# The delta rule on compact 64x64 matrices and quarter tiles, its inverse transposed in blocks by VectorE, the two sequences' stages interleaved

## The edit

The two directions of one tile of tokens become one unit of work (`p` = 0 or 1 in a sequence). All matrices of the inverse are kept compact: 64x64 per head and chunk, 128 partitions by 512 columns for two directions, four heads and two chunks. Every product of a level is made of sixteen matmuls of 64x64 weights and 64 columns, which alternate between the upper and the lower 64 rows and 64 columns of the array. ACT makes one copy of 512 columns per product and unit. The product for the transposed inverse is gone, as is the transpose of the first mask on PE: DVE transposes the whole unit in 32x32 blocks after each addition, which is complete because the inverse has no entries outside such blocks until level 5; level 5 adds to the transpose alone.

U and W read the transposed inverse, with weights or rows of 64. The scaling of keys and values moves from DVE to ACT, as eight activations of 128 columns per tile and direction; the copy of U moves from ACT to DVE. Decays are made for both directions at once. Those of tiles 2 and 3 (the second sequence) are made inside levels 1 and 3 of the first sequence, and their products in levels 2 and 4. The scan of the first sequence is cut into reads and writes, which stand between the products of levels 1 to 4 of the second. A ring of three banks holds the levels' products. The constants shrink by one unit of 512 columns; a clearing of four units on POOL is gone. SP's two waits ahead of the output projection's weights name the new semaphores.

```diff
-    c = np.zeros((P, 12 * U), np.float32)
+    c = np.zeros((P, 11 * U), np.float32)
...
+        QD = [h4(units(a + q)) for a in (42, 26) for q in range(4)]
+        KD = [h4(units(a + q)) for a in (46, 30) for q in range(4)]
+        UV = [h4(units(a + q)) for a in (50, 34) for q in range(4)]
+        KW = [h4(units(a + q)) for a in (54, 38) for q in range(4)]
+        QK, AA = ([both(a) for a in at] for at in ((22, 23, 58, 59), (24, 25, 60, 61)))
+        XX, XT, AL, ZZ = ([both(a), both(a + 1)] for a in (62, 64, 82, 84))
+        W_BANK = [((5, 6), (7, k)) for k in (0, 2)]
...
-            sp.wait_ge(m_uw, 2 * 8)
+            sp.wait_ge(c_oc, 8)
+            sp.wait_ge(m_w, 8)
             sp.dma_start(wo, w_out0[:, :, :]).then_inc(ld_wo, 16)
...
+            def decays(t):
+                pe.wait_ge(m_r, t + 1)
+                if t >= 2:
+                    pe.wait_ge(m_d, t - 1)
+                mm(pb[5 + t % 2][:, :], chunk_ones, RG[t % 2], start=True, stop=True)
+                if t:
+                    pe.wait_ge(m_qe, 2 * t)
+                for d in range(2):
+                    for u in range(2):
+                        i = mm(h4(pb[3 + d][:, :])[:, :, halves[u]], half_ones[u], RG[t % 2][:, d, :, :],
+                               start=True, stop=True)
+                i.then_inc(m_gb, 1)
+                if t >= 2:
+                    pe.wait_ge(m_q, 2 * t - 3)
+                out = pb[(7, 2, 7, 7)[t]][:, :].rearrange("p (k h c) -> p k h c", k=2, h=HEADS)
+                for k, src in enumerate((kT, qT)):
+                    for h in range(HEADS):
+                        for u in range(2):
+                            toks = slice(t * P + u * CHUNK, t * P + (u + 1) * CHUNK)
+                            i = mm(out[halves[u], k, h, :], kT[:, h, toks], src[:, h, toks], start=True, stop=True)
+                i.then_inc(m_kq, 1)
...
+            def chunk_products(out, lhsT, rhs):
+                out = out.rearrange("p (d h c) -> p d h c", d=2, h=HEADS)
+                for d in range(2):
+                    for h in range(HEADS):
+                        for rows in halves:
+                            i = mm(out[rows, d, h, :], lhsT[rows, d, h, :], rhs[rows, d, h, :], start=True, stop=True)
...
+            def level_z(b, lv):
+                for p in range(2):
+                    m = 20 * b + 4 * (lv - 1) + p
+                    pe.wait_ge(m_al, 12 * b + 2 * lv + p + 1)
+                    pe.wait_ge(m_xt, 10 * b + 2 * (lv - 1) + p + 1)
+                    ring_free(m)
+                    chunk_products(pb[m % 3][:, :], AL[p], XT[p]).then_inc(m_y, 1)
+            def level_x(b, lv):
+                for p in range(2):
+                    m = 20 * b + 4 * (lv - 1) + 2 + p
+                    pe.wait_ge(m_yc, 10 * b + 2 * (lv - 1) + p + 1)
+                    ring_free(m)
+                    if lv < 5:
+                        chunk_products(pb[m % 3][:, :], ZZ[p], XX[p]).then_inc(m_xp, 1)
+                    else:
+                        chunk_products(pb[m % 3][:, :], XX[p], ZZ[p]).then_inc(m_xp, 1)
...
+            def uw_products(b):
                 for q in range(4):
+                    n, p, d = 4 * b + q, q // 2, q % 2
+                    pe.wait_ge(m_s, n + 1)
+                    pe.wait_ge(m_xc, 12 * b + 10 + p + 1)
                     if q >= 2:
+                        pe.wait_ge(m_uc, n - 1)
+                        pe.wait_ge(m_wc, n - 1)
                     for h in range(HEADS):
+                        for rows in halves:
+                            i = mm(h4(pb[3 + q % 2][:, :])[rows, h, :], XT[p][rows, d, h, :], UV[n][rows, h, :],
+                                   start=True, stop=True)
+                    i.then_inc(m_u, 1)
                     for h in range(HEADS):
+                        for u, rows in enumerate(halves):
+                            i = mm(pb[W_BANK[b][q % 2][u]][:, h * CHUNK:(h + 1) * CHUNK], KW[n][rows, h, :],
+                                   XT[p][rows, d, h, :], start=True, stop=True)
+                    i.then_inc(m_w, 1)
...
+            decays(0)
+            decays(1)
+            for lv in range(1, 6):
+                level_z(0, lv)
+                if lv in (1, 3):
+                    decays(2 + lv // 2)
+                level_x(0, lv)
+            pe.wait_ge(m_qe, 8)
+            pe.wait_ge(m_d, 4)
+            pe.wait_ge(m_q, 4)
+            uw_products(0)
+            pe.wait_ge(m_uc, 4)
+            pe.wait_ge(m_wc, 4)
+            pe.wait_ge(m_qd, 4)
+            pe.wait_ge(m_kd, 4)
+            pe.wait_ge(m_b, 4)
+            for lv in range(1, 6):
+                level_z(1, lv)
+                if lv < 5:
+                    scan_read(0, lv - 1)
+                level_x(1, lv)
+                if lv < 5:
+                    scan_write(0, lv - 1)
+            pe.wait_ge(c_oc, 8)
+            pe.wait_ge(c_sc, 6)
+            uw_products(1)
...
+            for s in range(4):
+                scan_read(1, s)
+                scan_write(1, s)
...
+            def decay_exps(t):
+                act.wait_ge(m_gb, t + 1)
+                for d in range(2):
+                    n = 2 * t + d
+                    af(QD[n], h4(pb[3 + d][:, :]), ACT.Exp).then_inc(m_qe, 1)
+                    act.wait_ge(m_qe, n + 1)
+                    last = QD[n][:, :, 63:128:64] if d == 0 else QD[n][:, :, 0:128:64]
+                    af(gls[:, n, :, :], last, ACT.Copy).then_inc(m_gl, 1)
+                act.wait_ge(m_d, t + 1)
+                af(DD[t % 2], DD[t % 2], ACT.Exp).then_inc(m_e, 1)
+            def z_copies(b, lv):
+                for p in range(2):
+                    m = 20 * b + 4 * (lv - 1) + p
+                    act.wait_ge(m_y, 10 * b + 2 * (lv - 1) + p + 1)
+                    af(ZZ[p].rearrange("p d h c -> p (d h c)"), pb[m % 3][:, :], ACT.Copy).then_inc(m_yc, 1)
+            def scaled_rows(n):
+                t, d = n // 2, n % 2
+                for h in range(HEADS):
+                    af(KW[n][:, h, :], ktok[:, t, h, :], ACT.Copy, scale=gt[:, KBS, t, 4 * d + h:4 * d + h + 1])
+                    i = af(UV[n][:, h, :], vtok[:, t, h, :], ACT.Copy, scale=gt[:, BETA, t, 4 * d + h:4 * d + h + 1])
+                i.then_inc(m_s, 1)
...
+            act.wait_ge(g_gate, 2)
+            act.wait_ge(t_kvc, 8)
+            decay_exps(0)
+            decay_exps(1)
+            for lv in range(1, 6):
+                z_copies(0, lv)
+                if lv in (1, 3):
+                    decay_exps(2 + lv // 2)
+                if lv < 5:
+                    scaled_rows(lv - 1)
+            w_copies(0)
+            for lv in range(1, 6):
+                z_copies(1, lv)
+                if lv < 5:
+                    scaled_rows(3 + lv)
+            w_copies(1)
...
+            def decay_gaps(t):
+                dve.wait_ge(m_gb, t + 1)
+                if t >= 2:
+                    dve.wait_ge(m_q, t - 1)
+                gaps = DD[t % 2]
+                sums = gt[:, GC, t, :].rearrange("p (d h) -> p d h", d=2)
+                link(v.tensor_tensor(gaps, pb[5 + t % 2][:, :].rearrange("p (d h c) -> p d h c", d=2, h=HEADS),
+                                     bc(sums, B4, 3), ALU.subtract))
+                v.scalar_tensor_tensor(flat(gaps), flat(gaps), -1.0, flat(gaps), ALU.mult, ALU.min).then_inc(m_d, 1)
+            def decayed_products(t):
+                dve.wait_ge(m_e, t + 1)
+                dve.wait_ge(m_kq, t + 1)
+                src = pb[(7, 2, 7, 7)[t]][:, :].rearrange("p (k h c) -> p k h c", k=2, h=HEADS)
+                v.tensor_tensor(AA[t], bc(src[:, 0, :, :], B4, 1), DD[t % 2], ALU.mult).then_inc(m_a, 1)
+                v.tensor_tensor(QK[t], bc(src[:, 1, :, :], B4, 1), DD[t % 2], ALU.mult).then_inc(m_q, 1)
+            def start_inverse(b, p):
+                dve.wait_ge(m_al, 12 * b + p + 1)
+                if b:
+                    dve.wait_ge(m_w, 2 * p + 2)
+                v.tensor_tensor(XX[p].rearrange("p d h c -> p (d h) c"), AL[p].rearrange("p d h c -> p (d h) c"),
+                                bc(eye_c, [P, 2 * HEADS, CHUNK], 1), ALU.add).then_inc(m_xc, 1)
+                dve.wait_ge(m_xc, 12 * b + p + 1)
+                v.transpose(flat(XT[p]), flat(XX[p])).then_inc(m_xt, 1)
+            def level_update(b, lv, p):
+                m = 20 * b + 4 * (lv - 1) + 2 + p
+                dve.wait_ge(m_xp, 10 * b + 2 * (lv - 1) + p + 1)
+                if lv < 5:
+                    v.tensor_tensor(flat(XX[p]), flat(XX[p]), pb[m % 3][:, :], ALU.add).then_inc(m_xc, 1)
+                    dve.wait_ge(m_xc, 12 * b + 2 * lv + p + 1)
+                    v.transpose(flat(XT[p]), flat(XX[p])).then_inc(m_xt, 1)
+                else:
+                    v.tensor_tensor(flat(XT[p]), flat(XT[p]), pb[m % 3][:, :], ALU.add).then_inc(m_xc, 1)
...
+            decay_gaps(0)
+            decay_gaps(1)
+            decayed_products(0)
+            decayed_products(1)
```

(70 more changed lines are left out.)

472 lines of the change are left out of this document (153 added, 319 removed).

## The program it belongs to

```python
diff = gc[..., :, None] - gc[..., None, :]
decay = jnp.where(tril, jnp.exp(jnp.where(tril, diff, 0.0)), 0.0)
kk = jnp.einsum('bhncd,bhnsd->bhncs', k_beta, k) * decay
a_mat = jnp.eye(CHUNK, dtype=f32) + jnp.where(strict, kk, 0.0)
u = lax.linalg.triangular_solve(a_mat, v_beta, left_side=True, lower=True, unit_diagonal=True)
w = lax.linalg.triangular_solve(a_mat, k_beta * jnp.exp(gc)[..., None], left_side=True, lower=True, unit_diagonal=True)
qk = jnp.einsum('bhncd,bhnsd->bhncs', q, k) * decay
...
def step(S, xs):
    qk_i, qd_i, kd_i, u_i, w_i, gl_i = xs
    v_new = u_i - jnp.einsum('bhcd,bhde->bhce', w_i, S)
    o = jnp.einsum('bhcd,bhde->bhce', qd_i, S) + jnp.einsum('bhcs,bhse->bhce', qk_i, v_new)
    S = S * gl_i[..., None, None] + jnp.einsum('bhcd,bhce->bhde', kd_i, v_new)
    return S, o
```

## Baseline

| | us |
|---|---|
| three runs, median (lowest to highest) | 1485.84 (1481.27 to 1486.16) |
| the profiled execution, its own time | 1488.39 |
| its span, first to last instruction | 1486.2 |
| PE busy | 1253.9 (84%) |
| DVE busy | 441.5 (30%) |
| ACT busy | 308.8 (21%) |
| POOL busy | 252.9 (17%) |
| DMA, mean | 184 GB/s |

### One profiled run, no edit

How to read it: one execution, slowest core, us unless ns; L and a number is a source line. 1 busy time by engine, 2 the same in 40 slices (tenths; PEclk the granted TensorE clock), 3 DMA queues, 4 the chain that set the end, 5 groups by cost and what they waited for, 6 DMA issues and landing times.

```text
span 1486.2 us, 13987 instructions
## 1 busy us (share of the span) xinstructions
PE 1253.9 (84%) x5554; PEld 671.9 (45%) x5554; DVE 441.5 (30%) x1003; ACT 308.8 (21%) x725; POOL 252.9 (17%) x247
## 2 busy tenths in 40 slices
PE   6999999987987987959878883899989959888781
PEld 3444446566987983533322221446444533232230
DVE  2512210444544542431110012204991421111104
ACT  3111113042322322111110111202671111111101
POOL 1000000445605600011111001101330011111002
PEclk9999997997997998969998997898999969999996
DMA  9111100000000035068999997004400169999984
GB/s 357 57 57 57 58 0 0 0 0 1 2 1 1 1 132 226 29 243 342 428 426 431 429 425 314 10 0 182 177 1 15 40 243 410 429 432 425 429 357 178
DMA packets 26682, 272.88 MB, mean 184 GB/s; under 512 B 7072, under 2 KB 7600, under 8 KB 16688
## 3 DMA queue, kind: packets, MB, share of 16 engines
q1 hardware_dynamic: 17392, 255.08, 41.3%
q0 software_dynamic: 9216, 16.80, 3.0%
HBM read 265.56 MB, written 23.07 MB: 194 GB/s over the span
## 4 chain that ended last, share of the span: by engine, by line
PE 60%; DMA 23%; DVE 9%; issue 4%; ACT 3%; POOL 1%; SPq 0%; POOLq 0%; DVEq 0%; ACTq 0%
DMA arena<-w_gu_dram 19%; PE bank L528 13%; PE bank L830 10%; PE bank L804 8%; PE bank L937 5%; PE bank L610 5%; PE bank L569 2%; PE bank L838 2%; PE bank L673 2%; PE bank L576 2%; DVE arena L1660 1%; DVE mx L1663 1%; PE bank L512 1%; DMA arena<-yk_dram 1%; DVE arena L1635 1%
## 5 line engine op out<-in xcount | busy, mean ns | idle before, releaser
L830 PE MATMUL bank<-arena 128*64 128x512 f32 x1024 | 255.7, 657 | 54.6 <-DMA arena<-w_gu_dram 52.7
L528 PE MATMUL bank<-arena 128*128 128x512 f32 x448 | 194.7, 593 | 0.7 <-ACT arena L1024 0.7
L830 PEld LDWEIGHTS bank<-arena 128*64 128x64 f32 x1024 | 78.6, 150 | 229.4 <-issue 157.3
L528 PEld LDWEIGHTS bank<-arena 128*128 128x128 f32 x448 | 84.6, 190 | 107.9 <-issue 106.9
L838 PE MATMUL bank<-arena 128*64 128x512 f32 x512 | 116.9, 598 | 19.1 <-ACT arena L1165 19.1
L804 PE MATMUL bank<-arena 128*128 128x512 f32 x256 | 115.3, 603 | 0.0
L610 PE MATMUL bank<-arena 128*128 128x64 f32 x704 | 97.0, 293 | 18.4 <-POOL arena L1743 15.8
L1805 POOL DMA_INDIRECT yk_dram<-arena x32 | 32.1, 1004 | 429.3 <-DVE arena L1589 413.1
L610 PEld LDWEIGHTS bank<-arena 128*128 128x128 f32 x704 | 93.0, 211 | 22.4 <-POOL arena L1743 18.0
L1583 DVE TENSOR_TENSOR arena<-arena,bank 128x256 f32<-128x256 f32 x32 | 13.5, 421 | 300.2 <-ACT arena L1161 300.2
L804 PEld LDWEIGHTS bank<-arena 128*128 128x128 f32 x256 | 48.0, 193 | 54.5 <-issue 54.4
(11 more groups left out here) (245 smaller groups left out, 1548.6 us busy)
## 6 DMA issues: line engine op xcount, KB each, us to landing
arena<-w_gu_dram SPq DMA_DIRECT2D x32, 4096.0 KB, 23.7
...
```

The source lines that it names most:

```text
L528: i = mm(pb[m % 4][:, :], wchunk[c % 3][:, k, (m % 4) * P:(m % 4 + 1) * P], HT[:, k, :], start=(k == 0), stop=(k == KT - 1))
L830: i = mm(out[cols, :], xT[:, k, cols], w[:, h, k, :], start=(k == 0), stop=(k == KT - 1))
```

## Timing with the edit

Change in run time: -5.1%.

| | us |
|---|---|
| before, four runs, median (lowest to highest) | 1484.01 (1481.27 to 1486.16) |
| after, four runs, median (lowest to highest) | 1407.73 (1406.24 to 1413.06) |
| ratio, 95% interval | 0.949 (0.9462 to 0.9519) |
| profiled execution of after: own time, span | 1406.67, 1404.9 |

The change saves 76 us, 5.1%. The forecast was 1423 us, with 63 saved.

What follows compares the result with a forecast made beforehand. PE was taken to bound the levels, paying for 128 weight columns; 18.5+40.7+9+43+9.5+20 = 140.7 us at full clock, plus 6 of hand-overs and 13 of half clock, 160 against 223.2: 63 saved, 1423 us, range 1400 to 1452.

Steps and rivals of the forecast that it cites:

- the start: From the delta rule's first sum with ones to the first level's product: 18.5 us, POOL alone on the path at its end.
- levels 1 to 4 of the first sequence: First sequence's inverse, in PE's order Z0, Z1, X0, X1 with DVE's updates: 11.5, 7.4, 10.4 and 7.4 us.
- the clock term: PE at half clock after waiting 11 us for POOL, until U and W end: 27 us, half taken, 13.
- below 0.8 in the first sequence's levels: Sign expected in the profile after: PE's granted clock below 0.8 in the levels of the first sequence.
- hand-overs and waits of the mixed stretch: Second sequence's levels with first scan: 0.6 us per level for hand-overs; waits of 1.2, 1.2 and about 0.7 within 43.
- the quarter tile: One 64x64 product on PE in the levels: 34 ns a record, 32 records in 1.1 us, bounds 31 and 105 ns.
- The case with hidden hand-overs and a clock that hardly falls: Rival for the delta rule: PE's clock hardly falls and hand-overs hide, 146 us, total 1409; chance 0.13.
- No overlap: Rival: quarter tiles in the levels don't overlap, 53 ns a record, 1.7 us per product, total 1445; chance 0.15.
- Half clock to the end of the first U and W: Rival: PE stays at half clock until the first U and W end, 14 us more than forecast, 1437; chance 0.12.
- Slower than before: Rival: quarter tiles cost 105 ns a record, delta rule 262 us with half clock, 39 slower, total 1525; chance 0.04.
- DVE's transposes and POOL slow each other: Rival: beside POOL's masks a transpose takes 1.64 us for 0.69, 18 times, 17 us, total 1440; chance 0.1.
- Nothing interleaves: Rival: the second sequence's tiles wait behind the first's, 20 us less saved, total 1443; chance 0.03.

## Afterwards

### Why the prediction was right or wrong

The stages, as forecast and as the trace after has them. "With hand-overs" adds the 0.6 per level; the clock is in the measured rows.

| stage | at full clock | with hand-overs | measured |
|---|---|---|---|
| start | 18.5 | 18.5 | 19.0 |
| levels, first sequence | 40.7 | 43.7 | 43.2 |
| U and W | 9 | 9 | 10.4, of which 2.06 waiting for POOL |
| levels with scan | 43 | 46 | 39.5 |
| U and W | 9.5 | 9.5 | 9.1 |
| scan | 20 | 20 | 19.8 |
| half clock | | 13 | |
| sum | 140.7 | 160 | 141.0 |

- **Right: what bounds it.** PE paid for weights of 128 columns. A level went from some 90 records of 105 and 118 ns to 128 of 30, and five levels alone from 58.7 to 25.6 us. All of what was saved reached the end.
- **Right: the start.** 19.0 for 18.5, with POOL alone on the path: it began its first scaling at 343.31, 8.9 us after the start where I had 8.7, and its own work took 10.1 us for 9.7. One of its masks of Q K' took 1.71 for 1.27 while DVE worked.
- **Right: levels 1 to 4 of the first sequence, by their path.** The forecast ends a level with DVE's second transpose. The windows above end it with PE's next product, which needs the first transpose alone. Cut at the second transposes (366.11, 373.44, 385.36, 393.52) the five levels take 12.7, 7.3, 11.9, 8.2 and 3.0 us for 11.5, 7.4, 10.4, 7.4 and 4.0. The lower clock is 1.55 of the first, 1.6 of the third and 0.8 of the fourth; without it they are 11.2, 7.3, 10.3, 7.3 and 3.0. In levels 2 and 4 ACT released PE, 2.2 us behind the level's start where I had 2.0 (366.11 to 368.30); its activations of 128 columns show 390 ns each but start 0.29 apart, close to my 0.28.
- **Mis-sized: the clock term.** It had 13 us. In the trace, PE's records at the lower level cost over those at the upper: 1.55 in level 1 (3.63 for 2.08), 1.6 in level 3, 1.7 in levels 4 and 5 (4.70 for 3.01), and 1.3 behind 406.94 (96 records in 4.30 for 3.01). That is 6.2, of which 0.9 falls into PE's wait for DVE between levels 4 and 5: 5.3 of time. The run with unused products has 0.96 in these levels, where a short stretch at the lower level is left, and they are 3.1 shorter. The forecast "below 0.8 in the first sequence's levels" failed: they have 0.83, 1.00, 0.86, 0.82 and 0.94. I had carried the stretch at 0.50 of the earlier trace rows to the end of U and W; PE came back to its upper level in level 1, behind the first 64 records.
- **Mis-sized: hand-overs and waits of the mixed stretch.** From 414.00 to 446.46 PE is busy for 32.46 of 32.46 us: the scan's products stand wherever a level would wait. The 3 us of hand-overs there are nothing, and of the 3.1 forecast for waits 0.5 is left. In the first sequence a hand-over costs some 0.1 (DVE ends at 373.44, PE starts at 373.55), and DVE's three steps of a level are as much shorter, 3.95 for 4.2 (369.49 to 373.44): without the clock the five levels sum to 39.1, under the 40.7 without hand-overs.
- **Mis-sized: the quarter tile.** 30.4 ns for 34, below my lower bound of 31. In the mixed stretch, where nothing hides it, 640 records are 2.3 us less; in the first sequence's levels it shortens the path by a part of as much.

Together: without the clock the measured sum is 135.7, against 146.7 forecast, and the clock is 5.3 for 13. The full-clock sum of 140.7 met the measured 141.0 by luck: what I left out of it, and what I took too high in it, came out equal. From the first sum with ones to the norm's product (334.40 to 476.62) the stretch is 142.2, 0.2 above the 142 below which I had called myself wrong. The case with hidden hand-overs and a clock that hardly falls (1409, chance 0.13) came nearest, and I had given it too little.

The rivals:

- **No overlap** is refuted: 30 ns where it had 53, with both row halves writing one bank at once. The Trainium skill ("TensorEngine Tiling (Array Packing)", Gotcha 1: PSUM Pressure) says that different row tiles cannot access one PSUM bank at the same time. The trace doesn't agree for this case, 1280 records of 64x64 tiles in different partitions of a bank; the measurement decides. Without alternation the rival's 53 was there, 55 ns. The tiles that alternate lie in other rows and in other columns of the array; which of the two the overlap needs, no run separates.
- **Half clock to the end of the first U and W** is refuted: the windows of the first sequence's levels have 0.82 to 1.00, and U and W 1.00.
- **Slower than before** is refuted for the change: its tiles cost 30 ns, not 105. But its mechanism, thin records at the lower clock, is what the run without alternation showed, at 93 ns and 0.50, and that run is slower than before.
- **DVE's transposes and POOL slow each other** is refuted: 711 to 714 ns in all twenty (the forecast counted 18), with POOL's masks beside many of them. The addition L1466, which reads two tiles in SBUF, takes 0.68 where POOL stands idle and 1.28 to 1.51 beside it. The Trainium skill ("GPSIMD Engine Reference", 1. Specifications) puts contention between GpSimd and those VectorE instructions that have two SBUF inputs or run in a mode with two ports; the trace agrees for the two inputs, in both instructions.
- **Nothing interleaves** was priced at 20 us. The stages do interleave, and taking it out costs about 5. The 20 had no sum behind it; in separate levels PE is busy 22.34 of 25.60 us, so there is little left for another stage to fill.
